# The second norm's weight applied after the transposes, in the roundings, and the last feed-forward step's roundings in another order

**Profile.** How to read it: one execution, slowest core, us unless ns; L and a number is a source line. 1 busy time by engine, 2 the same in 40 slices (tenths; PEclk the granted TensorE clock), 3 DMA queues, 4 the chain that set the end, 5 groups by cost and what they waited for, 6 DMA issues and landing times.

```text
span 444.3 us, 5970 instructions; the slowest of 8 cores (442.3 to 444.3 us)
## 1 busy us (share of the span) xinstructions
PE 421.5 (95%) x2248; PEld 351.3 (79%) x2248; DVE 333.6 (75%) x449; ACT 286.6 (65%) x403; POOL 21.5 (5%) x36
## 2 busy tenths in 40 slices
PE   0998999999999999999999999999999999999984
PEld 0986897897878787888888888889887788888863
DVE  1638779784559596786956676973999999988794
ACT  3558658838914186464747666855857987877783
POOL 1110000000200000210211000100000000000000
PEclk9999999999999999999999999999999999999998
DMA  7999999795722100004718999995999999999961
GB/s 209 258 343 335 329 322 301 244 342 174 225 61 88 47 8 2 30 1 144 283 12 306 286 296 330 339 303 183 277 338 333 351 299 333 339 340 305 330 252 47
DMA packets 29372, 103.81 MB, mean 234 GB/s; under 512 B 3616, under 2 KB 3744, under 8 KB 29344
## 3 DMA queue, kind: packets, MB, share of 16 engines
q1 hardware_dynamic: 27504, 97.66, 67.4%
q10 hardware_dynamic: 1152, 4.19, 3.0%
q0 software_dynamic: 688, 1.58, 1.3%
HBM read 102.90 MB, written 0.52 MB: 233 GB/s over the span
## 4 chain that ended last, share of the span: by engine, by line
PE 73%; DMA 9%; DVE 9%; ACT 4%; SPq 3%; issue 2%; ACTq 0%; DVEq 0%
PE ps L609 15%; DMA raw<-wstream 9%; PE ps L563 8%; PE ps L919 8%; PE ps L564 8%; PE ps L565 8%; DVE wbuf L1373 5%; PE ps L586 3%; PE ps L588 3%; PE ps L587 3%; PE ps L932 2%; ACT wbuf L1045 2%; PE ps L1008 2%; PE ps L1010 2%; PE ps L620 2%; PE ps L1009 2%
## 5 line engine op out<-in xcount | busy, mean ns | idle before, releaser
L1373 DVE TENSOR_TENSOR wbuf<-raw,wbuf 128x1024 fp32r<-128x1024 f32 x170 | 202.3, 1231 | 37.2 <-ACT wbuf L1045 36.9
L1045 ACT ACTIVATE wbuf<-raw 128x1024 fp32r<-128x1024 f32 x170 | 172.0, 1056 | 43.4 <-DMA raw<-wstream 30.8
L563 PE MATMUL ps<-wbuf,h_hi 128*128 128x512 f32 x168 | 67.5, 402 | 3.1 <-DVE wbuf L1373 2.6
L564 PE MATMUL ps<-wbuf,h_hi 128*128 128x512 f32 x168 | 65.6, 391 | 0.0
L565 PE MATMUL ps<-wbuf,h_lo 128*128 128x512 f32 x168 | 65.6, 390 | 0.0
L609 PE MATMUL ps<-ht_hi,wbuf 128*128 128x512 f32 (+3 forms) x256 | 60.0, 356 | 0.0
L609 PEld LDWEIGHTS ps<-ht_hi,wbuf 128*128 128x128 f32 x256 | 44.3, 188 | 6.7
L563 PEld LDWEIGHTS ps<-wbuf,h_hi 128*128 128x128 f32 x168 | 31.5, 188 | 13.5 <-DVE wbuf L1373 6.3
L609 PE MATMUL ps<-ht_lo,wbuf 128*128 128x512 f32 (+3 forms) x128 | 37.4, 373 | 0.0
L565 PEld LDWEIGHTS ps<-wbuf,h_lo 128*128 128x128 f32 x168 | 31.5, 188 | 6.8
L564 PEld LDWEIGHTS ps<-wbuf,h_hi 128*128 128x128 f32 x168 | 31.6, 188 | 5.7
(11 more groups left out here) (249 smaller groups left out, 698.2 us busy)
## 6 DMA issues: line engine op xcount, KB each, us to landing
raw<-wstream SPq DMA_DIRECT2D x162, 512.0 KB, 10.2
xt_raw<-xt SPq DMA_DIRECT2D x8, 512.0 KB, 19.1
x_all<-xtok ACTq DMA_DIRECT2D x8, 512.0 KB, 5.2
raw<-xblk SPq DMA_DIRECT2D x8, 512.0 KB, 9.3
x_raw<-x3t SPq DMA_DIRECT2D x4, 256.0 KB, 8.1
x_sub<-xtok SPq DMA_DIRECT2D x2, 512.0 KB, 21.1
x<-xtok SPq DMA_DIRECT2D x1, 512.0 KB, 7.3
gain_sb<-gain SPq DMA_DIRECT2D x1, 512.0 KB, 8.4
```

The source lines that it names most:

```text
L563: pe.matmul(dst, x_hi[:, k, :], w_lo[:, kk, :], start=first, stop=False)
L564: pe.matmul(dst, x_hi[:, k, :], w_hi[:, kk, :], start=False, stop=False)
L1045: act.activation(rounded_or_low[WHI[u]][:, :], raw[RAW[u]][:, :], ACT.Copy).then_inc(rounded, 1)
L1373: dve.tensor_tensor(rounded_or_low[RAW[u]][:, :], raw[RAW[u]][:, :], rounded_or_low[WHI[u]][:, :].bitcast(F32), ALU.subtract).then_inc(spl ...
```

**Old kernel.**

- time, median of 3 runs: 447.38 us (446.77 to 447.73)
- the profiled execution's own time: 445.89 us
- its span, slowest core (core 0): 444.3 us (cores: 442.3 to 444.3)
- granted TensorE clock, core 0: 0.996
- busy: PE / DVE / ACT: 421.5 us (95%) / 333.6 us (75%) / 286.6 us (65%)
- HBM traffic: 103.81 MB, mean 234 GB/s
- the chain that ended last: PE 73%, DMA 9%, DVE 9%, ACT 4%
- ACT rounding of one unit / DVE subtraction: 1056 ns / 1231 ns

**Computes.**

```
# x: (1, 1024, 1024) float32; FFN_HIDDEN = 2816
mix = sigmoid(ga) * (attn_out @ w_branch_a) + sigmoid(gb) * (gla_out @ w_branch_b)
x = x + mix @ w_out                       # units wo0, wo1 of the kernel
h2 = rmsnorm(x, norm2_g)                  # x * rsqrt(mean(x*x) + eps) * norm2_g
g, u = split(h2 @ w_ffn_in)               # units in0 .. in10, 256 columns of g and of u each
x = x + (silu(g) * u) @ w_ffn_down        # units down0 .. down10
return rmsnorm(x, norm_f_g)
```

**Modification.** The weight of the second norm is loaded transposed, as a column of 128 values for each of the eight blocks (4 KB instead of a row of 4 KB spread to 512 KB). `x2` is turned without it; ACT and DVE apply it as a scale per partition while they round and split the turned blocks, in four operations of 128x128 for each half instead of one of 128x512. The multiplication into `x2g` goes away. DVE tells PE after every two blocks instead of after four. In the last feed-forward step, ACT and DVE treat two units ahead instead of four before SiLU, two more after the rounding of the step before, and the last two behind the rounding of the last `hidden`.

```diff
-            pe.wait_ge(h2_ready, 1)
+            turn_half(0, x2_ready, x2, h2_turned)      # was x2g_ready, x2g; the same for half 1
             for j in range(2):
+                pe.wait_ge(h2_ready, j + 1)
                 token_unit("in0", j, bank(0), h2_hi, h2_lo)
...
-            pe.wait_ge(h2_ready, 2)
             for f in range(2):
                 for j in range(2, 4):
+                    pe.wait_ge(h2_ready, j + 1)
                     token_unit(f"in{f}", j, bank(f), h2_hi, h2_lo)
...
+            def round_gained(n):                                                    # ACT
+                act.wait_ge(gain2_loaded, 16)
+                act.wait_ge(h2_turned, n + 1)
+                for c in range(4):
+                    inst = act.activation(h2_hi[:, 4 * n + c, :], ps[:, 6 + n, c * P:(c + 1) * P], ACT.Copy,
+                                          scale=gain2[:, 4 * n + c:4 * n + c + 1])
+                inst.then_inc(h2_rounded, 1)
             square_half(0, x2_ready, ss2, squared2)
-            round_half(0, h2_hi, h2_turned, h2_rounded)
+            round_gained(0)
             square_half(1, x2_ready, ss2, squared2)
             round_until(FIRST["in1"] + 1 + MIDDLE_AHEAD)
-            round_half(1, h2_hi, h2_turned, h2_rounded)
+            round_gained(1)
...
-                    ahead(f"in{f}", FFN_AHEAD)
+                    ahead(f"in{f}", FFN_AHEAD if f < FFN_STEPS - 1 else 2)          # ACT and DVE
...
                 if f == FFN_STEPS - 1:
+                    round_until(LAST[f"down{f - 1}"])                               # DVE: split_until
+                elif f == FFN_STEPS:
                     round_until(UNITS - 1)
...
-            def gained_half(n):                                                     # DVE
-                group_done(dve, f"wo{n}")
-                cols = add_half(n, x2_ready)
-                dve.wait_ge(x2_ready, n + 1)
-                dve.tensor_tensor(x2g[:, cols], x2[:, cols], gain2[:, cols], ALU.mult).then_inc(x2g_ready, 1)
-            gained_half(0)
+            def split_gained(n):
+                dve.wait_ge(h2_rounded, n + 1)
+                for c in range(4):
+                    inst = dve.scalar_tensor_tensor(h2_lo[:, 4 * n + c, :], ps[:, 6 + n, c * P:(c + 1) * P],
+                                                    gain2[:, 4 * n + c:4 * n + c + 1],
+                                                    h2_hi[:, 4 * n + c, :].bitcast(F32), ALU.mult, ALU.subtract)
+                    if c % 2:
+                        inst.then_inc(h2_ready, 1)
+            group_done(dve, "wo0")
+            add_half(0, x2_ready)
             split_until(LAST["wo1"] + MIDDLE_AHEAD - 2)
-            split_half(0, h2_lo, h2_hi, h2_rounded, h2_ready)
-            gained_half(1)
+            split_gained(0)
+            group_done(dve, "wo1")
+            add_half(1, x2_ready)
             split_until(FIRST["in1"] + MIDDLE_AHEAD - 1)
-            split_half(1, h2_lo, h2_hi, h2_rounded, h2_ready)
+            split_gained(1)
```

More of the change, by code:

```diff
@@ L202, in block_program @@
     glagain_in = given("glagain", [1, GV])
-    gain2_in = given("gain2", [1, D])
+    gain2t = given("gain2t", [P, KC])
     gainf_in = given("gainf", [1, D])
@@ L309, in block_program @@
         x2 = sb("x2", 52, [P, D])
-        gain2 = sb("gain2_sb", 56, [P, D])
         gainf = sb("gainf_sb", 60, [P, D])
@@ L338, in block_program @@
         b_gate = vecs[:, KC:KC + HEADS]
+        gain2 = vecs[:, 12:12 + KC]
         GK_BANK = (0, 4, 2, 4)
@@ L363, in block_program @@
         restart_loaded, gla_mask_loaded, late_loaded = sem("restart_loaded"), sem("gla_mask_loaded"), sem("late_loaded")
+        gain2_loaded = sem("gain2_loaded")
         consts_set, gla_gain_loaded = sem("consts_set"), sem("gla_gain_loaded")
@@ L399, in block_program @@
             sem(n) for n in ("mix_ready", "mix_turned", "mix_rounded", "mix_split"))
-        x2_ready, squared2, summed2, root2, rstd2_ready, x2g_ready, h2_turned, h2_rounded, h2_ready = (
-            sem(n) for n in ("x2_ready", "squared2", "summed2", "root2", "rstd2_ready", "x2g_ready", "h2_turned",
+        x2_ready, squared2, summed2, root2, rstd2_ready, h2_turned, h2_rounded, h2_ready = (
+            sem(n) for n in ("x2_ready", "squared2", "summed2", "root2", "rstd2_ready", "h2_turned",
                              "h2_rounded", "h2_ready"))
@@ L458, in _ @@
                     sp.dma_start(x2[:, :], xtok[1]).then_inc(late_loaded, 16)
-                    sp.dma_start(gain2[:, :], gain2_in.to_broadcast([P, D])).then_inc(late_loaded, 16)
                     sp.dma_start(gainf[:, :], gainf_in.to_broadcast([P, D])).then_inc(late_loaded, 16)
@@ L480, in _ @@
             pool.dma_start(b_gate, bgate).then_inc(bias_loaded, 16)
+            pool.dma_start(gain2, gain2t).then_inc(gain2_loaded, 16)
             pool.wait_ge(bias_loaded, 16)
@@ L980, in _ @@
             token_unit("wo1", 2, bank(5), mix_hi, mix_lo)
-            turn_half(0, x2g_ready, x2g, h2_turned)
+            turn_half(0, x2_ready, x2, h2_turned)
             token_unit("wo1", 3, bank(5), mix_hi, mix_lo)
-            pe.wait_ge(h2_ready, 1)
             for j in range(2):
+                pe.wait_ge(h2_ready, j + 1)
                 token_unit("in0", j, bank(0), h2_hi, h2_lo)
-            turn_half(1, x2g_ready, x2g, h2_turned)
+            turn_half(1, x2_ready, x2, h2_turned)
             for j in range(2):
                 token_unit("in1", j, bank(1), h2_hi, h2_lo)
-            pe.wait_ge(h2_ready, 2)
             for f in range(2):
                 for j in range(2, 4):
+                    pe.wait_ge(h2_ready, j + 1)
                     token_unit(f"in{f}", j, bank(f), h2_hi, h2_lo)
@@ L1763, in _ @@
             split_until(LAST["wo1"] + MIDDLE_AHEAD - 3)
-            dve.wait_ge(late_loaded, 48)
+            dve.wait_ge(late_loaded, 32)
             def add_half(n, ready):
@@ L1769, in add_half @@
                 return cols
-            def gained_half(n):
-                group_done(dve, f"wo{n}")
-                cols = add_half(n, x2_ready)
-                dve.wait_ge(x2_ready, n + 1)
-                dve.tensor_tensor(x2g[:, cols], x2[:, cols], gain2[:, cols], ALU.mult).then_inc(x2g_ready, 1)
-            gained_half(0)
+            def split_gained(n):
[6 more added lines that the diff above has]
+                        inst.then_inc(h2_ready, 1)
+            dve.wait_ge(gain2_loaded, 16)
+            group_done(dve, "wo0")
+            add_half(0, x2_ready)
             split_until(LAST["wo1"] + MIDDLE_AHEAD - 2)
-            split_half(0, h2_lo, h2_hi, h2_rounded, h2_ready)
-            gained_half(1)
+            split_gained(0)
+            group_done(dve, "wo1")
+            add_half(1, x2_ready)
             split_until(FIRST["in1"] + MIDDLE_AHEAD - 1)
-            split_half(1, h2_lo, h2_hi, h2_rounded, h2_ready)
+            split_gained(1)
             def sum_halves(ss, total_, squares, summed):
@@ L1794, in _ @@
                 if f < FFN_STEPS:
-                    ahead(f"in{f}", FFN_AHEAD)
+                    ahead(f"in{f}", FFN_AHEAD if f < FFN_STEPS - 1 else 2)
                     dve.wait_ge(silu_ready, f + 1)
@@ L1806, in _ @@
                 if f == FFN_STEPS - 1:
+                    split_until(LAST[f"down{f - 1}"])
+                elif f == FFN_STEPS:
                     split_until(UNITS - 1)
@@ L1930 @@
         "glagain": np.ascontiguousarray(np.asarray(gla_norm_g)),
-        "gain2": np.ascontiguousarray(np.asarray(norm2_g)),
+        "gain2t": np.ascontiguousarray(np.asarray(norm2_g).reshape(KC, P).T),
         "gainf": np.ascontiguousarray(np.asarray(norm_f_g).reshape(1, D)),
```

**Estimate beforehand.** TensorE was taken to bound the kernel from 330 us on, running almost without gaps. The terms +1.5, -1.2, -0.3, +0.1 and 0 summed to about +0.1 us, giving 447.4 us, range 446.0 to 448.7.

**After the run.** About level: a run takes 0.4% less time than it did.

| | before | after |
|---|---|---|
| time, median | 447.36 us (446.21 to 447.73, 6 runs) | 445.45 us (6 runs: 444.27 to 445.76, and one of 493.05) |
| ratio | | 0.996, 95% interval 0.9941 to 0.998 |
| the profiled execution's own time | 445.89 us | 445.44 us |
| its span, slowest core | 444.3 us (core 0) | 443.5 us (core 6) |
| HBM traffic | 103.81 MB | 103.29 MB |

The run of 493.05 us, in which one die was granted a lower clock, is left out of the ratio. The change is faster by 1.9 us, 0.4%. The two profiled executions differ by less than the medians do, because the one of before was the shortest of all executions of that kernel.

A forecast was written before the change was run, and what follows sets the result against it.

The forecast's parts named there:

- the loss after the norm: Around the second norm: longer scaled operations on ACT and DVE make TensorE wait more up to the first `hidden`, +1.5 us.
- the first half's low parts: Second norm: ready in pairs, they let TensorE start `in0` about when it did before.
- that a wait of TensorE that is added or removed counts in full: From 330 us to the end: TensorE runs without gaps but for a few short waits, so each wait changes the time fully.
- what the weight waits give back: Around 424 us: a later TensorE no longer meets small waits for weights, -0.3 us.
- the lighter load: The saved 0.5 MB load lies ahead of a stretch where transfers idle anyway: 0.
- the last step: Last feed-forward step: the new order lets SiLU and `hidden` run before the late roundings, about -1.2 us.
- the last splits: End of the last feed-forward step: these splits now come later, +0.1 us.
- The way to a slower time: Last four units' splits, queued behind the last `hidden`'s operations, hold TensorE by 1.2 us: 448.7 us; chance of slower 0.26.
- The way to a faster time: Slack before the last step takes up the delay after the norm: 446.0 us; chance of faster 0.30.

**Why the prediction was wrong.**

The forecast was no change, 447.4 us with a range of 446.0 to 448.7; measured were 445.45 us, 0.4% faster. **The main cause is the new order of the last feed-forward step**: with it alone in the kernel before, the ratio was 0.9949 (0.9933 to 0.9966), 2.0 us; with the weight in the roundings alone it was 0.9999 (0.9982 to 1.0016). Both ran on inputs of zeros, beside the kernel before on a second chip. The forecast had about -1.1 us for the first and +1.2 us for the second.

All stretches below are measured between starts of TensorE's transposes: of `mix`, and of the eleven `hidden`, one for each feed-forward step.

- **Right in its sum: the loss after the norm.** Forecast was +1.5 us up to the first `hidden`, from four operations of 1.13 us in all on each engine in place of one. Measured: 28.0 us became 29.3 us on every core, +1.3 us. One step in it missed: the first half's low parts were to be ready about when they were before, but TensorE waited 0.54 us for them, where the kernel before shows no such wait.
- **Wrong: that a wait of TensorE that is added or removed counts in full.** It was read from an engine that is busy nearly all the time. But in the feed-forward steps TensorE uses weights faster than they come. A step of six units (3.15 MB) takes it 8.41 us (the transposes of `hidden` after the change, core 6, start at 419.64 and 428.05), while the view by windows of the kernel before, core 0, shows the transfers busy throughout (columns: window, length, busy time and count of PE, PEld, DVE, ACT and POOL, granted TensorE clock, DMA share, GB/s):

```profile
380.00:390.00 10.00, 10.00 (x47) 8.22 (x46) 9.29 (x11) 7.38 (x10) 0.00 (x0) 1.00 1.00 343
400.00:410.00 10.00, 10.00 (x47) 8.23 (x46) 8.46 (x9) 7.25 (x9) 0.00 (x0) 1.00 0.99 305
```

  At 305 to 343 GB/s, six units take 9.2 to 10.3 us; TensorE would need 374 GB/s (3.15 MB in 8.41 us). The Trainium skill, "DMA: Bandwidth & Descriptors", section "Where 436 GB/s comes from", gives about 358 GB/s as the HBM limit of one core; the rows lie below it. So TensorE lives on a lead that shrinks by some 0.8 to 1.9 us a step and runs out near the end. A delay ahead of such a stretch can be given back as shorter weight waits in it: on one chip, the stretch from the first to the tenth `hidden` took 75.2 to 77.3 us with the old norm and 73.1 to 75.0 us with the new one (these two kernels differ in the order of the last step as well), and the 1.3 us cost nothing in the time (ratio 0.9999).
- **Wrong in size: what the weight waits give back.** The forecast allowed -0.3 us, for small waits near 424 us in the timeline of core 0. On that core the seven whole steps ahead of the last one took 8.43 or 8.44 us and the last one 9.36 us, which is 0.93 us more; its timeline of PE before the change:

```profile
418.01 0.38 PE L620 MATMUL ps<-ident,hidden 128*128 128x128 f32 x2
...
424.52 0.50 PE L563 MATMUL ps<-wbuf,h_hi 128*128 128x512 f32 x1 [0.20 <-DVE wbuf L1373]
...
427.37 0.38 PE L620 MATMUL ps<-ident,hidden 128*128 128x128 f32 x2
```

  The idle time at the rows is less than what the waits cost from start to start. After the change the stretch from the first to the tenth `hidden` went from 74.16 to 73.08 us on core 0, -1.1 us; on the others it lost 0.2 to 2.0 us. How much of this the lighter load gives, which the forecast put at nothing, and how much the later start, stays open: the runs with the load put back or taken out alone came at a granted clock of 0.81, where these waits are gone.
- **Right in kind, too small in size: the last step.** Forecast was that SiLU and `hidden`, freed from the roundings that wait for transfers, save 1.2 us. From the tenth `hidden` to the last one the stretch went from 4.32 to 2.97 us on core 0, -1.35 us. But that was the core that waited least: on the others it went from 4.34 to 5.62 us down to 2.97, up to -2.65 us.
- **Missed: the clock behind the wait.** On three cores of the kernel before, the granted clock fell to 0.50 just behind TensorE's wait for the last `hidden`, and the 24 products that follow took 7.3 us instead of 5.7. After the change no core waits there, and all take 5.7 to 5.9 us. With the new order alone no core's clock fell there either; with the weight in the roundings alone it fell on two. The Trainium skill, "TensorE: Matmul & The Clock Gate", section "What's actually happening", gives 1.2 and 2.4 GHz as the two levels of this gate; the rows agree, with 0.50 and 1.00 of the full clock.
- **Right: the last splits**, +0.1 us: 5.67 to 5.77 us on core 0. The way to a slower time that was named, splits behind the last `hidden` that hold TensorE by 1.2 us, did not come.

The forecast's sum was +1.5 - 1.2 - 0.3 + 0.1 = +0.1 us. With the measured sizes it is +1.3 - 1.35 - 1.1 + 0.1 = -1.0 us on core 0 (112.18 to 111.15 us from the first transposes of `mix` to the last product), and -3.2 us on core 3, whose wait was the longest (114.31 to 111.15 us). In the mean of the eight cores it is +1.3 - 1.94 - 0.95 - 0.5 = -2.1 us, close to the -1.9 us of the time. So the delay that was given back explains 0.65 us of the miss, the smaller loss after the norm 0.2 us, and the last step, read from the core that waits least and without the clock, about 1.3 us. The way to a faster time that the forecast named itself, a delay that is taken up before the last step, came true in part; alone it did not make the kernel faster (0.9999).

Core 0 was slowest in the profiled execution because it came to this part late. The mean clocks of other executions point to another core. In the traces of the kernel before and of the weight in the roundings alone, the cores whose clock fell have a mean granted clock of 0.992 or 0.993 over the whole span, and the others 0.995 or more. On the second chip the kernel before had one to three cores at 0.994 or less in each of the 15 executions in which every core's mean was above 0.99, and in 12 of them the slowest core was one of these. With the new order alone there was one such core in seven executions, and after the whole change, on the first chip, none in five executions.

**What to carry to other kernels.**

Before a wait of a busy engine is priced in full, compare what it uses in a step with what the transfers deliver in that time. Where they are the slower, an earlier delay can come free, as the 1.3 us did here, and what counts is a wait behind the last transfers. In the last step, put the operations that need no further weights ahead of the roundings that wait for them: each engine works in its program's order, so one late transfer holds all that stands behind it. With the old order SiLU began at 430.30 us, behind two roundings, though the transposes that follow its input's last product had begun at 427.15 (core 6, weight in the roundings alone). And where the time is that of the slowest core, read a stretch on all cores, since the core that the profile shows may be the one that waits least there.

**What the runs showed of the hardware that was not expected.**

The clock fell after short waits, and not after every one: in the kernel before, after waits of 1.9 to 2.1 us on three cores, not after 1.2 to 1.7 us on the five others; with the weight in the roundings alone, on inputs of zeros, after 1.7 us on core 6 and 2.3 us on core 3, but not after 1.7 us on core 5 and 2.2 us on core 7. Each fall cost 1.6 us in the 24 products behind it. What decides between these cores is not shown.

The kernel before took 447.4 and 448.9 us in the two sets of runs that granted TensorE its full clock in the feed-forward steps, and 468 to 472 us on three chips where the traces taken beside it show 0.81 in most of these steps. The 0.4% of this change was not to be seen at the lower clock: the order alone measured 0.9993 (0.9962 to 1.0023) there and 0.9949 (0.9933 to 0.9966) at the higher clock. At 0.81 a step took TensorE 9.72 us instead of 8.41, about as long as its transfers, and with the old order too the stretch that was in dispute, from the tenth `hidden` to the last, took 2.97 to 3.33 us and not 4.3 to 5.6.
